# Cross-attention with the key weights as stationary operand, and the memory loaded once per layer and transposed on the chip

### What is the reference?

```python
def cross_attention(x, mem_k, mem_v, wq, wo):
    B, T, _ = x.shape
    q = (x @ wq).reshape(B, T, MEM_HEADS, MEM_HEAD_DIM)
    k = mem_k.reshape(B, -1, MEM_HEADS, MEM_HEAD_DIM)
    v = mem_v.reshape(B, -1, MEM_HEADS, MEM_HEAD_DIM)
    s = jnp.einsum('bqhd,bkhd->bhqk', q, k).astype(F32) * (MEM_HEAD_DIM ** -0.5)
    p = jax.nn.softmax(s, axis=-1).astype(x.dtype)
    o = jnp.einsum('bhqk,bkhd->bqhd', p, v).reshape(B, T, D_MODEL)
    return o @ wo
...
    p_mem_k = jnp.einsum('bmd,lde->lbme', mem_prompt, xa_wk)
    p_mem_v = jnp.einsum('bmd,lde->lbme', mem_prompt, xa_wv)
```

### What does the change do?

The key products swap their operands: 128 x 128 blocks of the key weights are stationary and the 104 columns of the query pair move, so the result comes out transposed, in one post bank. VectorE adds the halves with a reduction from there; the evacuation and the transposing products of these tiles are gone. The memory is loaded once per layer, by row; TensorE transposes it behind query tiles 2 and 3, and ScalarE copies it to MEM_KT. The scores and means move up by one tile in the order. For the running stream the memory rows are an identity and the cached keys and values stand in the weights' place.

```diff
@@ -80,7 +80,8 @@
                 self.post("ln10", 4, high=True)
             self.linear(f"wq{l}", 4, 4, high=True)
             for i in range(16):
-                self.linear(f"wk{l}", i + 1, 1, start=i)
+                self.stream(f"wk{l}", i + 1, start=i)
+                self.post(f"wk{l}", i + 1, start=i)
                 if i in PM_BEHIND:
                     self.post(f"pm{l}", 2 * PM_BEHIND.index(i) + 2, high=True, start=2 * PM_BEHIND.index(i))
...
@@ -300,6 +301,9 @@
         for name, (s, n) in RAW_USED.items():
             if PLAN.chunk_of[name, 0] == c:
                 return sem(s), n
+        for l in range(DEPTH):
+            if chunk[f"wk{l}", 0] <= c <= chunk[f"wk{l}", 15]:
+                return post_ready, post[f"wk{l}", c - chunk[f"wk{l}", 0]] + 1
         return chunk_used, 2 * SPLIT_NUMBER[c] + 2
 
...
@@ -404,7 +408,7 @@
     def _(pe):
         MM = nc.tensor.matmul
 
-        def run_tile(name, i, after_first=None):
+        def run_tile(name, i, after_first=None, behind_each=None):
 
             t = tile[name, i]
             _, _, c0, per = PLAN.tiles[t]
@@ -426,6 +430,8 @@
                         last.then_inc(chunk_used, 1)
                 if j == 0 and after_first is not None:
                     after_first()
+                if behind_each is not None:
+                    behind_each(j)
 
         def free_post(p):
...
@@ -667,12 +673,27 @@
                     last.then_inc(post_ready, 1)
                 layer("pool", 4, fold_tile, needs=("band", 3))
                 normed("ln10")
-            layer(f"wq{l}", 4, transpose_tile, needs=(f"ln{l}0", 3))
+            def memory_transposes(j, l=l):
+
+                if j == 0:
+                    pe.wait_ge(sem("mem_v_in"), 16 * (l + 1))
+                if j >= 4:
+                    pe.wait_ge(sem("mem_kt_out"), 8 * l + j - 3)
+                for n in range(4):
+                    k, m = 2 * j + n // 2, n % 2
+                    last = nc.tensor.transpose(ps[:, 4 + j % 4, n * P:(n + 1) * P], MEM_V[:, m, k * P:(k + 1) * P], ID[:, :])
+                last.then_inc(sem("mem_kt_sums"), 1)
+
+            pe.wait_ge(post_used, post[f"ln{l}0", 3] + 1)
+            for i in range(4):
+                run_tile(f"wq{l}", i, (lambda: transpose_tile(f"wq{l}", i - 1)) if i else None,
+                         (lambda j: memory_transposes(4 * (i - 2) + j)) if i >= 2 else None)
+            transpose_tile(f"wq{l}", 3)
 
             def scores(pair, n, l=l):
 
                 pe.wait_ge(post_used, post[f"wk{l}", 8 * pair + 2 * n + 1] + 1)
-                pe.wait_ge(sem("mem_kt_in"), 16 * (l + 1))
+                pe.wait_ge(sem("mem_kt_out"), 8 * (l + 1))
                 for k in range(4 * n, 4 * n + 4):
                     last = MM(ps[0:PAIR, 4 + pair, 0:NMEM], QLX[pair][:, k, :, :].rearrange("p h n -> p (h n)"),
...
@@ -692,7 +713,6 @@
                 p, pair = post[f"pm{l}", i], i // 4
                 free_post(p)
                 pe.wait_ge(sem("xa_pt_out"), 2 * l + pair + 1)
-                pe.wait_ge(sem("mem_v_in"), 16 * (l + 1))
                 for kk in range(4):
                     k = 4 * (i % 4) + kk
                     for m in range(2):
...
@@ -701,22 +721,35 @@
                 last.then_inc(post_ready, 1)
 
 
-            behind = {3: [lambda: scores(0, 0)], 5: [lambda: scores(0, 1)], 7: [lambda: scores(0, 2)],
-                      9: [lambda: scores(0, 3)], 11: [lambda: scores(1, 0)], 12: [lambda: probabilities(0)],
-                      13: [lambda: means(0), lambda: means(1), lambda: scores(1, 1)],
-                      14: [lambda: means(2), lambda: means(3)], 15: [lambda: scores(1, 2)]}
-
-            def wk_behind(i):
-                if i:
-                    transpose_tile(f"wk{l}", i - 1)
+            behind = {2: [lambda: scores(0, 0)], 4: [lambda: scores(0, 1)], 6: [lambda: scores(0, 2)],
+                      8: [lambda: scores(0, 3)], 10: [lambda: scores(1, 0)], 11: [lambda: probabilities(0)],
+                      12: [lambda: means(0), lambda: means(1), lambda: scores(1, 1)],
+                      13: [lambda: means(2), lambda: means(3)], 14: [lambda: scores(1, 2)], 15: [lambda: scores(1, 3)]}
+
+            def key_product(i, l=l):
+
+                c, p = chunk[f"wk{l}", i], post[f"wk{l}", i]
+                free_post(p)
+                for half in range(2):
+                    pe.wait_ge(chunk_split, 2 * SPLIT_NUMBER[c] + half + 1)
+                x = [stationary(f"wk{l}", i, 0, kk) for kk in range(4)]
+                for m in range(4):
+                    out = ps[:, post_bank(p), m * PAIR:(m + 1) * PAIR]
+                    high = lambda kk: WHIGH[:, high_slot(c, kk // 2), 512 * (kk % 2) + m * P:512 * (kk % 2) + (m + 1) * P]
+                    low = lambda kk: WLOW[:, raw_slot(c), 512 * kk + m * P:512 * kk + (m + 1) * P]
+                    for kk in range(4):
+                        read = MM(out, high(kk), x[kk], start=(kk == 0), stop=False)
+                        if m == 3 and kk % 2:
+                            read.then_inc(chunk_used, 1)
+                    for kk in range(4):
+                        last = MM(out, low(kk), x[kk], start=False, stop=(kk == 3))
+                last.then_inc(post_ready, 1)
+
+            pe.wait_ge(post_used, post[f"wq{l}", 3] + 1)
+            for i in range(16):
+                key_product(i)
                 for work in behind.get(i, ()):
                     work()
-
-            pe.wait_ge(post_used, post[f"wq{l}", 3] + 1)
-            for i in range(16):
-                run_tile(f"wk{l}", i, lambda: wk_behind(i))
-            transpose_tile(f"wk{l}", 15)
-            scores(1, 3)
 
             def wv_second():
...
@@ -927,7 +960,23 @@
                     high(post["band", g])
                 layer_folded("pool", 4)
                 normed("ln10")
-            layer_transposed(f"wq{l}", 4, high)
+            def keys_out(j, l=l):
+                act.wait_ge(sem("mem_kt_sums"), 8 * l + j + 1)
+                A(MEM_KT[:, 2 * j:2 * j + 2, :], ps[:, 4 + j % 4, :].rearrange("p (k n) -> p k n", k=2), ACT.Copy
+                  ).then_inc(sem("mem_kt_out"), 1)
+
+            act.wait_ge(sem("ln_x"), 4 * (LNS.index(f"ln{l}0") + 1))
+            for i in range(4):
+                if i >= 2:
+                    for j in range(3):
+                        ahead(chunk[f"wq{l}", 4 * i + j], FOLDING)
+                        keys_out(4 * (i - 2) + j)
+                evacuate(f"wq{l}", i)
+                if i >= 2:
+                    keys_out(4 * (i - 2) + 3)
+                if i < 3:
+                    ahead(chunk[f"wq{l}", 4 * i + 3], FOLDING)
+                high(post[f"wq{l}", i])
 
             def exponentials(pair, l=l):
...
@@ -935,12 +984,12 @@
                   bias=NEG_PEAK[0:PAIR, pair:pair + 1], accum_out=EXP_SUM[0:PAIR, pair:pair + 1]).then_inc(sem("xa_exp"), 1)
 
             for i in range(16):
-                evacuate(f"wk{l}", i, then=FOLDING)
+                ahead(chunk[f"wk{l}", i], FOLDING)
                 if i == 10:
                     exponentials(0)
-                if i in (13, 14):
-                    high(post[f"pm{l}", 2 * i - 26])
-                    high(post[f"pm{l}", 2 * i - 25])
+                if i in (12, 13):
+                    high(post[f"pm{l}", 2 * i - 24])
+                    high(post[f"pm{l}", 2 * i - 23])
             exponentials(1)
             for i in range(4):
...
@@ -1020,9 +1069,7 @@
 
         def memory(l):
 
-            G.dma_start(MEM_V[:, :, :], a[f"mem_v{l}"]).then_inc(sem("mem_v_in"), 16)
-            normalised(f"ln{l}0")
-            G.dma_start(MEM_KT[:, :, :], a[f"mem_kt{l}"]).then_inc(sem("mem_kt_in"), 16)
+            G.dma_start(MEM_V[:, :, :], a["mem_rows"]).then_inc(sem("mem_v_in"), 16)
             pool.wait_ge(sem("xa_scores"), 2 * l + 2)
             gains(f"ln{l}1")
...
@@ -1112,6 +1159,11 @@
                 dve.wait_ge(post_ready, p + 1)
                 V.tensor_copy(*dst(p)).then_inc(post_used, 1)
             return consume
+
+        def folded(p, dst):
+            dve.wait_ge(post_ready, p + 1)
+            halves = ps[:, post_bank(p), 0:4 * PAIR].rearrange("p (k h n) -> p k n h", k=4, h=2)
+            V.tensor_reduce(dst, halves, AX.X, ALU.add).then_inc(post_used, 1)
 
         def residual(name, ln, scaled=False, inputs=()):
...
@@ -1379,7 +1431,7 @@
             def transposed_queries(p):
                 i = PLAN.posts[p][1]
                 n = i % 8 // 2
-                return QLX[i // 8][:, 4 * n:4 * n + 4, i % 2, :], post_view(p)
+                return QLX[i // 8][:, 4 * n:4 * n + 4, i % 2, :]
 
             def probabilities(pair, l=l):
...
@@ -1391,8 +1443,8 @@
                 maxima(pair, ps[0:PAIR, 4 + pair, 0:NMEM], "xa", XA_SCALE)
 
             for i in range(16):
-                ahead(last_chunk(tile[f"wk{l}", i]), FOLDING)
-                copied(transposed_queries)(post[f"wk{l}", i])
```

(14 more changed lines are left out.)

### Where does the old version spend its time?

The page is one execution under the profiler, slowest core; times in us unless marked ns, Lnnn a source line. Parts: engine busy times, 40 slices in busy tenths (PEclk is TensorE's granted clock), DMA queues, the critical chain, the costliest instruction groups (busy, mean ns, idle before and its releaser), DMA issues.

```text
span 1506.1 us, 15009 instructions; the slowest of 8 cores (1494.1 to 1506.1 us)
## 1 busy us (share of the span) xinstructions
PE 1261.5 (84%) x5510; PEld 851.1 (57%) x5510; DVE 1215.0 (81%) x1295; ACT 1010.2 (67%) x1213; POOL 84.0 (6%) x92
## 2 busy tenths in 40 slices
PE   5999679899988999878778869999978877777786
PEld 5787446687655766655344446786545544544343
DVE  5867999766997887877777789768999887877777
ACT  4637668766865876766666638767868777766664
POOL 1000300002012000000000030002020000000000
PEclk9999799998777999979999969999989999999998
DMA  9982999998999999999999999997999999999994
GB/s 274 337 303 100 280 331 325 336 335 265 323 335 336 306 334 332 340 331 341 341 346 343 344 333 337 341 324 255 335 341 341 341 340 338 338 338 342 339 341 156
DMA packets 38493, 478.92 MB, mean 318 GB/s; under 512 B 4562, under 2 KB 4690, under 8 KB 6850
## 3 DMA queue, kind: packets, MB, share of 16 engines
q1 hardware_dynamic: 36000, 463.52, 91.6%
q0 software_dynamic: 2160, 14.01, 2.9%
q10 hardware_dynamic: 260, 0.43, 0.1%
HBM read 476.00 MB, written 1.95 MB: 317 GB/s over the span
## 4 chain that ended last, share of the span: by engine, by line
DMA 36%; PE 35%; DVE 22%; ACT 4%; issue 2%; POOL 1%; SPq 1%; DVEq 0%; ACTq 0%
DMA RAW<-in_w_layer 30%; DVE WLOW L1079 16%; PE ps L423 10%; PE ps L424 9%; PE ps L440 3%; ACT WHIGH L764 3%; PE ps L699 2%; DMA RAW<-in_w_pool 2%; PE ps L677 2%; DMA RAW<-in_w_memory 2%; PE ps L509 1%; PE ps L511 1%; PE ps L510 1%; PE ps L484 1%; PE ps L485 1%
## 5 line engine op out<-in xcount | busy, mean ns | idle before, releaser
L1079 DVE TENSOR_TENSOR WLOW<-RAW,WHIGH 128x1024 fp32r<-128x1024 f32 x874 | 1023.6, 1230 | 168.2 <-ACT WHIGH L764 167.6
L764 ACT ACTIVATE WHIGH<-RAW 128x1024 fp32r<-128x1024 f32 x874 | 857.7, 1047 | 240.1 <-DMA RAW<-in_w_layer 197.4
L423 PE MATMUL ps<-WHIGH,QS 128*104 128x512 f32 x720 | 314.7, 437 | 68.0 <-DVE WLOW L1079 56.8
L424 PE MATMUL ps<-WLOW,QS 128*104 128x512 f32 x720 | 297.3, 413 | 0.0
L423 PE MATMUL ps<-WHIGH,HS 128*104 128x512 f32 x512 | 231.4, 452 | 75.9 <-DVE WLOW L1079 73.1
L423 PEld LDWEIGHTS ps<-WHIGH,QS 128*104 128x104 f32 x720 | 128.7, 179 | 167.7 <-DVE WLOW L1079 92.3
L424 PE MATMUL ps<-WLOW,HS 128*104 128x512 f32 x512 | 214.0, 418 | 0.0
L423 PEld LDWEIGHTS ps<-WHIGH,HS 128*104 128x104 f32 x512 | 92.4, 180 | 187.1 <-DVE WLOW L1079 144.4
L424 PEld LDWEIGHTS ps<-WLOW,QS 128*104 128x104 f32 x720 | 129.1, 179 | 36.2
L423 PE MATMUL ps<-WHIGH,XS 128*104 128x512 f32 x304 | 132.7, 436 | 17.7 <-DVE WLOW L1079 12.6
L424 PE MATMUL ps<-WLOW,XS 128*104 128x512 f32 x304 | 126.9, 418 | 0.0
(11 more groups left out here) (197 smaller groups left out, 918.4 us busy)
## 6 DMA issues: line engine op xcount, KB each, us to landing
RAW<-in_w_layer SPq DMA_DIRECT2D x160, 2048.0 KB, 28.5
RAW<-in_w_memory SPq DMA_DIRECT2D x32, 2048.0 KB, 23.2
RAW<-in_w_first SPq DMA_DIRECT2D x42, 1024.0 KB, 17.6
RAW<-in_w_mem_out SPq DMA_DIRECT2D x4, 2048.0 KB, 19.7
MEM_V<-in_mem_v POOLq DMA_DIRECT2D x2, 2048.0 KB, 16.3
MEM_KT<-in_mem_kt POOLq DMA_DIRECT2D x2, 2048.0 KB, 18.2
RAW<-in_w_pool SPq DMA_DIRECT2D x2, 2048.0 KB, 30.1
XW_RAW<-in_x_window SPq DMA_DIRECT2D x4, 520.0 KB, 10.4
```

The source lines that it names most:

```text
L423: MM(out, x, high, start=(j == 0 and kk == 0), stop=False)
L424: last = MM(out, x, low, start=False, stop=(j == per - 1 and kk == 3))
L764: A(WHIGH[:, high_slot(c1, half), 0:width], RAW[:, raw_slot(c1), half * width:(half + 1) * width], ACT.Copy).then_inc(chunk_high, 1)
L1079: V.tensor_tensor(WLOW[:, raw_slot(c1), cols], RAW[:, raw_slot(c1), cols], WHIGH[:, high_slot(c1, half), 0:width].bitcast(f32), ALU.subtra ...
```

### What were the times without the change?

| | before |
| --- | --- |
| median of 3 runs (lowest to highest) | 1505.89 us (1504.58 to 1509.74) |
| profiled execution, its span | 1507.84 us, 1506.1 us |
| TensorE, VectorE, ScalarE busy | 84%, 81%, 67% of the span |
| moved by DMA | 478.92 MB, mean 318 GB/s |
| MEM_V<-in_mem_v | x2, 2048.0 KB each, 16.3 us to landing |
| MEM_KT<-in_mem_kt | x2, 2048.0 KB each, 18.2 us to landing |

### What happened to the run time?

Change in run time: +5.2%.

The changed kernel takes 1596.85 us as a median of 5 runs (1581.42 to 1612.76), against 1509.74 us for the kernel before in its 5 runs. The ratio is 1.0516, with a 95% interval of 1.0448 to 1.0583: slower, by more than three times what was forecast. The ratios leave out runs that were slower than their like (one half of the chip at a lower clock, or over 1.5% above the fastest), and so are not the quotients of these medians.

What follows compares the result with a forecast made beforehand. TensorE was taken to pace the key stage. Key products 27 us, less 4 for shorter tails, plus 6 for transposes, less 3 for loads, made 26 at most, taken as 22: 1528 us, range 1509 to 1548 us.

Steps and rivals of the forecast that it cites:

- TensorE sets the pace of the key stage: In cross-attention's key products TensorE is busy 67.01 of 70 us in layer 0 and 52.95 of 54 us in layer 1.
- a removed load cannot help a stream that waits for slots: Two dropped loads of 2,048 KB, about 6 us of stream each, were credited only 3 us in all.
- A tile becomes 32 matmuls, each paced by a weight load of about 0.11 us: Each key tile, 2.71 us before, was to take 3.5 us, limited by weight loads rather than the 104 streamed columns.
- 32 x 0.11 = 3.5 us as the price of all 32 tiles: The key tile price, from mean products with 32 weight loads in 3.65 us, was applied to both layers.
- the forecast's own term: Swapped key products were to cost 0.8 us more per tile, 13 us per layer, 27 us in both.
- The credit of 2 us a layer for a shorter tail: Behind the last key tile, a shorter tail was to give back some 2 us in each layer.
- The transposes of the memory cost 6 us: At query tiles 2 and 3, partly hidden in TensorE's slack: charged 2 us in layer 0, 4 us in layer 1.
- the removed loads give 3 us: Two memory loads fewer, about 6 us of the stream each, were credited 3 us in all.
- The way to the other side: Key weights load in half the time, a tile costs 1.8 us, stalls and loads go: 1481 us; faster given 0.18.

### Why the prediction had the direction and missed the size

The kernel took 1.0516 of the time before, some 78 us more, where 22 us more were forecast. The main cause: TensorE's clock. The swapped key products stream only 104 columns per load of 128 x 128 weights, and while they ran on the slowest core the granted clock stood at 0.50 for whole stretches of 20 us, though TensorE was 100% busy. A key tile then took 6.83 us, against 3.60 us at a clock of 1.00 and 2.71 us in the kernel before. With the same loads and 208 columns streamed per load, half of them of no use, the clock was 0.96 to 1.00 over both key stages on every core, and the kernel went from 1.0516 to 1.0185 of the time before.

- **TensorE sets the pace of the key stage, and what it loses there reaches the end.** Right. The two stages grew by 106.8 us and the span by 89.0 us. That a removed load cannot help a stream that waits for slots is not shown: the kernel with the single load and the transposes of the memory, but the key products as before, measured 1.0036 of before (0.999 to 1.0081), and it has two loads of 2,048 KB fewer and the transposes more, so that the one can hide the other.
- **A tile becomes 32 matmuls, each paced by a weight load of about 0.11 us, so 3.5 us in place of 2.71 us.** Right at the full clock: 3.60 us in the changed kernel and 3.57 us with twice the columns, which also shows that the load and not the stream is the limit. In "TensorE: Matmul & The Clock Gate", section "LDWEIGHTS (loading the stationary operand)", the Trainium skill states a time of the number of columns over 1.2 in nanoseconds, an estimate of 107 ns for 128 columns. At a clock of 1.00 the traces come near it, with a matmul every 0.112 to 0.113 us; at 0.50 they show one every 0.213 us, so here that figure holds at the higher level only.
- **32 x 0.11 = 3.5 us as the price of all 32 tiles.** This is the step that failed. The 0.11 us came from the mean products of the kernel before, which ran at the full clock (1.00 from 329 to 334 us), and the sum took for granted that the key stage keeps the 0.95 and 1.00 that it had before the change. The new products brought their own clock: 0.59 and 0.68 over the two stages of the slowest core. Its stages are 78.3 us longer than with twice the columns per load (47.3 and 31.1 us), and the sum had no term for that. By the ratios it is 3.3% of the time before (1.0516 - 1.0185), some 50 us. In layer 1 only the two cores that end last paid this price in full; the six others kept 0.87 to 0.89.
- **What the forecast's own term measured.** The sum itself is 1 us too high: 0.8 us more for each of 32 tiles is 26 us, not 27. With the clock up (the kernel that streams twice the columns), the two stages are 13.6 and 14.9 us longer than before (82.56 - 68.94 and 82.63 - 67.74), where 13 us each were forecast, and that kernel takes 1.0185 of before. So the price per tile was right for the higher level. The credit of 2 us a layer for a shorter tail cannot be seen in them: 16 tiles that are 0.86 us longer (3.57 - 2.71) make 13.8 us already.
- **The transposes of the memory cost 6 us, the removed loads give 3 us.** Together no more than a small part of the loss, as forecast: with this part alone the time cannot be told from no change (1.0036), and with the swapped key products alone, the memory loaded and used as before, the kernel costs as much as with both (1.0524 against 1.0516). The transposes were counted twice: the sum took 32 x 2 pieces and 7 us a layer, the trace has 32 in each layer, four of them in some 0.43 us, which is 3.4 us a layer.
- **The way to the other side, weights that load in half the time and a tile of 1.8 us.** It fell: with 104 and with 208 columns per load, at a clock of 1.00, these matmuls start 0.112 us apart and a tile takes 3.57 to 3.60 us.

### What carries over to other kernels?

A swap of the operands is priced twice: once by the count of weight loads, and once by the clock at which they will run. A row's price holds at the clock of its own stretch, so when the change gives TensorE another mix of loads and streamed columns, the same sum is to be made at the lower level too, and a busy share of 100% is no reason to leave that out. The second sum, with twice the 0.11 us as an estimate for half the clock, gives 32 x 0.22 = 7.0 us a tile and would have shown what was at stake; 6.83 us was measured. That the clock would fall could not be read from it.

### What did the runs show of the hardware that was not expected?

- TensorE can be 100% busy and stay at the lower level: 0.50 from 335 to 355 us and from 1040 to 1060 us in the changed kernel.
- Between and behind the two stages the changed kernel gave back 12.6 us of 107.3 us on core 3, compared with core 3 before (6.5 and 6.1 us). The removed load of MEM_KT is not the main reason: the kernel with the swapped key products alone, which keeps that load, gave back 10.6 us on the same core (7.1 and 3.5 us). What the reason is stays open.
